# Ten places for expert weights in one buffer, expert loads begun in the mixer, and GpSimd forming the low weight halves

## The diff under test

The tiles `gu0`, `ring`, `slot1`, `xx` and `work` become one buffer `mem` that is laid out by hand. Ten places of 2 MB in it take the expert weights in turn: matrix number 3e + (0, 1, 2) goes to place number mod 10. Five of the loads are issued behind mixer units, once the mixer's products that read the place are done. A further load waits only for the product that read its place ten matrices earlier. The gate and up matrices of an expert may lie at any distance, in either order, and are read by one operand with a stride between them. The expert loops are written out on all engines; in them GpSimd takes its indices straight from the table, with no copy first. Up to expert 6 TensorE issues gate and up of the next expert ahead of hidden transpose and down of this one, afterwards in expert order. The subtraction for the low half of all 38 mixer units moves from VectorE's stream, where it stood between other work, to GpSimd, in unit order.

```diff
+    PLACES = [0, UNIT, X, X + UNIT, X + 2 * UNIT, WEIGHTS + 2 * UNIT, WEIGHTS, WEIGHTS + UNIT, M_HIGH + UNIT, M_HIGH]
+    def place_of(e, what):
+        return number(e, what) % NP
+    def loads_of(e, what):
+        return number(e, what) // NP + 1
...
     @block.sync
+        def load_part(e, what, place):
+            sp.dma_start(part(PLACES[place], UNIT).rearrange("p (h n) -> p h n", h=2), expert_part(e, what)).then_inc(unit_loaded[place], 16)
+
+        PRELOADED_BEHIND = {
+            ("branch", 2, 0): [(0, GATE, ("branch", NJ - 1, 3))],
+            ("branch", 2, 1): [(0, UP, ("branch", NJ - 1, 3))],
+            ("out", 0): [(0, DOWN, ("gate2", 1, 3))],
+            ("out", 1): [(1, GATE, ("gate2", 1, 3))],
+            ("out", 3): [(1, UP, ("branch2", 1, 3))],
+        }
...
-        load_gate_up(1, 1, 0)
+            if units[n] in PRELOADED_BEHIND:
+                for e, what, used in PRELOADED_BEHIND[units[n]]:
+                    sp.wait_ge(product, made[used])
+                    load_part(e, what, place_of(e, what))
+
         sp.wait_ge(product, N_B + NCH)
-        load_down(0, 0)
+        load_part(1, DOWN, place_of(1, DOWN))
         sp.wait_ge(half_rows, 3)
-        load_gate_up(0, 0, 0)
+        load_part(2, GATE, place_of(2, GATE))
         sp.wait_ge(product, N_O)
-        load_gate_up(0, 0, 1)
-        load_gate_up(1, 1, 1)
-        load_down(1, 1)
+        load_part(2, UP, place_of(2, UP))
 
         for c in range(NCH):
             sp.wait_ge(h_scaled, c + 1)
             n = chunk_rows(c)
             sp.dma_start(xn2_dram[c * P:c * P + n], xn2[0:n, c]).then_inc(xn2_stored, 16)
 
-        load_down(2, 2)
         sp.wait_ge(xn2_stored, 16 * NCH)
+        load_part(2, DOWN, place_of(2, DOWN))
         for c in range(2):
             sp.wait_ge(xg_loaded[c], 16)
-        for m in range(2):
-            load_gate_up(2, 2, m)
-
-        def load_expert(e, s, after):
-
-            sp.wait_ge(gu_done, after)
-            for m in range(2):
-                load_gate_up(e, s, m)
-            sp.wait_ge(dn_done, after)
-            load_down(e, s)
-
-        for s in range(2):
-            load_expert(3 + s, s, 1 + s)
-        sp.wait_ge(dn_done, 3)
+        load_part(3, GATE, place_of(3, GATE))
+        for e in range(3, NE):
+            for what in (GATE, UP, DOWN):
+                n = number(e, what) - NP
+                if n >= 0:
+                    sp.wait_ge(dn_done if n % 3 == DOWN else gu_done, n // 3 + 1)
+                    load_part(e, what, place_of(e, what))
+        sp.wait_ge(dn_done, NE - 3)
         sp.dma_start(final_row, d["final_norm_g"].partition_broadcast(P)).then_inc(norm_rows_loaded, 16)
-        with sp.Fori(0, NE // 2 - 3) as i:
-            for s in range(2):
-                load_expert(2 * i + 5 + s, s, 2 * i + 4 + s)
-        load_expert(NE - 1, 0, NE - 2)
...
     @block.tensor
+        turn_rows_of(0)
+        gate_up_of(0)
+        turn_rows_of(1)
+        for e in range(AHEAD):
+            gate_up_of(e + 1)
+            finish(e)
+            turn_rows_of(e + 2)
+        finish(AHEAD)
+        for e in range(AHEAD + 1, NE):
+            gate_up_of(e)
+            if e + 1 < NE:
+                turn_rows_of(e + 1)
+            finish(e)
...
     @block.vector
-        def low_part(n):
-
-            s, kt = n % 3, depth(units[n])
-            dve.wait_ge(high_ready, n + 1)
-            v.tensor_tensor(w_low[s][:, 0:kt], w_raw[s][:, 0:kt], w_high[s][:, 0:kt].bitcast(F32), ALU.subtract).then_inc(low_ready, 1)
-
...
     @block.gpsimd
+        for n in range(len(units)):
+            s, kt = n % 3, depth(units[n])
+            pool.wait_ge(high_ready, n + 1)
+            g.tensor_tensor(w_low[s][:, 0:kt], w_raw[s][:, 0:kt], w_high[s][:, 0:kt].bitcast(F32), ALU.subtract).then_inc(low_ready, 1)
...
-            g.tensor_copy(idx_now[:, s:s + 1], block_rows[:, bass.ds(e, 1)]).then_inc(gather_idx[s], 1)
-            pool.wait_ge(gather_idx[s], turn + 1)
-            pool.sem_inc(waits_met, 1)
```

More of the change, by code:

```diff
@@ L120, in program @@
     ctx.enter_context(nc.allow_non_contiguous_dma(reason="block-diagonal corner of the SGU weights"))
[L123 to L129, removed]
+    UNIT = 4 * D
+    SIG, PE_X = 0, KW * T
+    YL = PE_X + (KW * PEXT + 7) // 8 * 8
+    M_HIGH = 2 * UNIT
+    CE_X = YL + 2 * KW * T
+    MID = CE_X + (KW * CEXT + 7) // 8 * 8
+    X = MID + 4736
+    U = X + 2 * KD * T
+    YC = U + KW * T
+    WEIGHTS = YC + KW * T
+    LATE = WEIGHTS + 3 * UNIT
+    STEP_W = LATE + 2 * KW * P
+    MEM = STEP_W + 1792
+    assert M_HIGH + KD * T <= MID and M_HIGH + 2 * UNIT <= X - 1112 and M_HIGH >= YL + KW * T
+    mem_at = next_place()
+    mem = sb("mem", [P, MEM])
     xh = sb("xh", [P, NCH * D])
-    ybr_at = next_place()
-    work = sb("work", [P, 3 * KW * T + 4736])
     cst = sb("cst", [P, NCONST])
-    bias_rows = sb("bias_rows", [P, KW, P])
-    pool_w = sb("pool_w", [P, KW, P])
     param = sb("param", [P, 160])
@@ L162, in program @@
[L162 to L171, removed]
@@ L181, in program, with part, rows_of @@
[L181 to L185, removed]
+    def part(first, n):
+        return mem[:, first:first + n]
+    def rows_of(first, q, n):
+        return part(first, q * n).rearrange("p (q t) -> p q t", t=n)
@@ new lines, in program @@
+    w_raw = [over(f"w_raw{s}", [P, KD, 256], F32, mem_at, WEIGHTS + s * UNIT) for s in range(3)]
+    w_low = [over(f"w_low{s}", [P, KD, 256], F32R, mem_at, WEIGHTS + s * UNIT) for s in range(3)]
+    w_high = [over(f"w_high{s}", [P, KD, 256], F32R, mem_at, WEIGHTS + s * UNIT + UNIT // 2) for s in range(3)]
+    x_high = over("x_high", [P, KD, T], F32R, mem_at, X)
+    x_low = over("x_low", [P, KD, T], F32R, mem_at, X + KD * T)
+    y_high = [over(f"y_high{b}", [P, KW, T], F32R, mem_at, first) for b, first in enumerate((PE_X, SIG, U))]
@@ new lines, in program @@
+    y_low = [over(f"y_low{b}", [P, KW, T], F32R, mem_at, first) for b, first in enumerate((YL, YL + KW * T, YC))]
+    m_high = over("m_high", [P, KD, T], F32R, mem_at, M_HIGH)
+    m_low = over("m_low", [P, KD, T], F32R, mem_at, MID)
+    glu_sig = rows_of(SIG, KW, T)
+    pext = rows_of(PE_X, KW, PEXT)
+    u = rows_of(U, KW, T)
+    cext = rows_of(CE_X, KW, CEXT)
+    step_w = mem[0:NS, STEP_W:STEP_W + KW * NS].rearrange("p (h s) -> p h s", s=NS)
+    bias_rows = rows_of(LATE, KW, P)
+    pool_w = rows_of(LATE + KW * P, KW, P)
@@ L203, in program @@
     junk = mid[:, 4 * W + 2 * P:4 * W + 2 * P + D]
[L204 to L220, removed]
@@ L223, in program @@
[L223 to L229, removed]
+    yb, yc = rows_of(YL + KW * T, KW, T), rows_of(YC, KW, T)
@@ new lines, in program, with take, scratch @@
+    sgu_rows = part(YL + KW * T, 2 * W).rearrange("p (a n) -> p a n", n=W)
+    wsT = rows_of(YL + KW * T + (KW - 1) * T, KW, P)
+    states = part(YL, 4 * W).rearrange("p (a n) -> p a n", n=W)
+    SPARE = [(M_HIGH + 2 * UNIT, X), (X + 3 * UNIT, WEIGHTS), (LATE, MEM)]
+    at = [first for first, _ in SPARE]
+    def take(area, n):
+        first = at[area]
+        at[area] += n
+        assert at[area] <= SPARE[area][1]
+        return first
+    def scratch(area, *shape):
+        v = part(take(area, int(np.prod(shape))), int(np.prod(shape)))
+        return v.rearrange("p (a b) -> p a b", b=shape[1]) if len(shape) == 2 else v
@@ new lines, in program, with number @@
+    yo = [scratch(2, W) for s in range(2)]
+    xg = [scratch(2, W) for s in range(2)]
+    hT = [scratch(2, 2, P) for s in range(2)]
+    xgT = [scratch(0, 4, P) for s in range(2)]
+    sig = [scratch(1, 256) for s in range(2)]
+    hid = [scratch(1, 256), scratch(2, 256)]
+    at = [first for first, _ in SPARE]
+    PLACES = [0, UNIT, X, X + UNIT, X + 2 * UNIT, WEIGHTS + 2 * UNIT, WEIGHTS, WEIGHTS + UNIT, M_HIGH + UNIT, M_HIGH]
+    GATE, UP, DOWN = range(3)
+    NP = len(PLACES)
+    def number(e, what):
+        return 3 * e + what
@@ new lines, in place_of, with unit, pair_columns @@
+    def place_of(e, what):
+        return number(e, what) % NP
+    def loads_of(e, what):
+        return number(e, what) // NP + 1
+    spare_places = [n % NP for n in range(3 * NE - NP, 3 * NE)]
+    def unit(place, lines):
+        return part(PLACES[place], UNIT).rearrange("p (k n) -> p k n", k=lines)
+    def pair_columns(places, k, first):
+        low, high = sorted(PLACES[place] for place in places)
+        columns = mem[:, low + k * DE + first:][:, 0:256]
+        return bass.AP(columns.tensor, columns.offset, [columns.ap[0], (high - low, 2), (1, 256)])
@@ L231, in program, with gate_up_places, gate_half, up_half @@
+    def gate_up_places(e):
+        return place_of(e, GATE), place_of(e, UP)
+    def gate_half(places):
+        return slice(0, 256) if PLACES[places[0]] < PLACES[places[1]] else slice(256, 512)
+    def up_half(places):
+        return slice(256, 512) if PLACES[places[0]] < PLACES[places[1]] else slice(0, 256)
+    final_row = part(PLACES[spare_places[0]], D)
```

(141 more changed lines are left out.)

140 lines of the change are left out of this document (40 added, 100 removed).

## What the kernel has to compute

```python
h = xn @ w_in                      # 1024 -> 5632: pool, sgu u/v, glu a/b, three gates
merged = ga * (ya @ wb_pool) + gb * (yb @ wb_sgu) + gc * (yc @ wb_conv)
x = x + merged @ w_out
# mixture: coarse top-1 of 4 groups, then top-2 of 8 experts in the group
def expert_block(args):
    tok_b, gate_b, e = args
    xb = x_pad[tok_b]
    hb = jax.nn.silu(xb @ w_gate_e[e]) * (xb @ w_up_e[e])      # 1024 -> 512
    return (hb @ w_down_e[e]) * gate_b[:, None]                # 512 -> 1024
y_prompt, y_sample = rms_norm(x + y)
```

## The kernel as it stood

| what | value |
|---|---|
| median of three runs | 1017.57 us |
| the profiled execution, its time and its span | 1016.67 us, 1014.8 us |
| mean granted TensorE clock | 0.954 |
| TensorE busy | 847.5 us, 84% |
| VectorE busy / ScalarE busy / GpSimd busy | 353.5 / 201.0 / 79.9 us |
| TensorE busy in 25 to 350 us | 324.57 of 325 us |
| VectorE busy in 25 to 350 us | 231.96 of 325 us |
| TensorE's wait for VectorE at L689 (first output product) | 7.2 us, once |
| 2 MB expert loads issued before 497 us, at | 414.95, 428.69, 443.91, 458.07, 458.48, 458.99, 475.73 us |
| next issues, loads at each | 497.43 (2), 506.03 (2), 519.13 (3), 532.23 (1), 547.36 (2), 553.61 (1), 560.62 (2) us |
| DMA busy share, GB/s in 500 to 520, 520 to 540, 540 to 560 us | 0.99, 412; 1.01, 406; 0.80, 315 |
| bytes of GpSimd's own DMA queue (rows gathered and scattered) | 8.93 MB |
| chain that ended last | PE 63%, DMA 27%, DVE 5% |

### Its profile

How to read it: one execution, slowest core, us unless ns; L and a number is a source line. 1 busy time by engine, 2 the same in 40 slices (tenths; PEclk the granted TensorE clock), 3 DMA queues, 4 the chain that set the end, 5 groups by cost and what they waited for, 6 DMA issues and landing times.

```text
span 1014.8 us, 13052 instructions
## 1 busy us (share of the span) xinstructions
PE 847.5 (84%) x5203; PEld 579.0 (57%) x5203; DVE 353.5 (35%) x511; ACT 201.0 (20%) x300; POOL 79.9 (8%) x136
## 2 busy tenths in 40 slices
PE   3999999999999997995598887878788777787860
PEld 2999999999999997992233323222222222222220
DVE  3277686899567536216300000000000000000007
ACT  6321333222214323215001110000000000000003
POOL 0000000000000000000102111111111011110100
PEclk9999999999999998998699999999999999999995
DMA  9322221213311315439598999999999999999936
GB/s 305 82 84 84 83 84 54 84 43 116 113 63 64 104 43 203 147 154 358 208 401 338 421 420 420 420 419 419 421 419 421 419 421 421 419 421 420 419 130 260
DMA packets 73654, 261.93 MB, mean 258 GB/s; under 512 B 8999, under 2 KB 42947, under 8 KB 48480
## 3 DMA queue, kind: packets, MB, share of 16 engines
q1 hardware_dynamic: 68496, 252.44, 63.3%
q0 software_dynamic: 5120, 8.93, 2.4%
HBM read 256.08 MB, written 13.74 MB: 266 GB/s over the span
## 4 chain that ended last, share of the span: by engine, by line
PE 63%; DMA 27%; DVE 5%; issue 2%; ACT 2%; SPq 1%; DVEq 0%; POOLq 0%; POOL 0%; ACTq 0%
PE ps L654 30%; DMA gu<-in_w_up_e 25%; PE ps L897 15%; PE ps L689 9%; PE ps L918 4%; PE ps L622 1%; PE ps L783 1%; PE ps L886 1%; SPq L540 1%; DVE xh L1617 1%; DVE xh L1624 1%; PE ps L908 0%; DVE xh L1616 0%; PE ps L849 0%; PE ps L836 0%
## 5 line engine op out<-in xcount | busy, mean ns | idle before, releaser
L1580 DVE TENSOR_TENSOR work<-ps,ffn_cols 128x512 f32<-128x512 f32 x32 | 22.1, 692 | 442.3 <-PE ps L886 442.3
L654 PE MATMUL ps<-x_high,w_high 128*128 128x272 f32 x640 | 174.1, 290 | 0.0
L654 PE MATMUL ps<-x_low,w_high 128*128 128x272 f32 x640 | 173.3, 290 | 0.0
L897 PE MATMUL ps<-gu,work 128*64 128x512 f32 x512 | 118.6, 617 | 18.4 <-DMA gu<-in_w_up_e 15.8
L654 PE MATMUL ps<-x_high,w_low 128*128 128x272 f32 x640 | 132.9, 289 | 0.0
L897 PE MATMUL ps<-slot,work 128*64 128x512 f32 x480 | 111.3, 618 | 22.6 <-issue 21.8
L654 PEld LDWEIGHTS ps<-x_low,w_high 128*128 128x128 f32 x640 | 121.1, 189 | 0.1
L654 PEld LDWEIGHTS ps<-x_high,w_high 128*128 128x128 f32 x640 | 121.0, 189 | 0.1
L654 PEld LDWEIGHTS ps<-x_high,w_low 128*128 128x128 f32 x640 | 100.5, 189 | 0.0
L897 PEld LDWEIGHTS ps<-gu,work 128*64 128x64 f32 x512 | 38.1, 142 | 97.9 <-issue 96.5
L897 PEld LDWEIGHTS ps<-slot,work 128*64 128x64 f32 x480 | 40.0, 141 | 92.8 <-issue 91.8
(11 more groups left out here) (238 smaller groups left out, 950.7 us busy)
## 6 DMA issues: line engine op xcount, KB each, us to landing
ring<-in_w_down_e SPq DMA_DIRECT2D x16, 2048.0 KB, 22.5
gu<-in_w_gate_e SPq DMA_DIRECT2D x16, 2048.0 KB, 17.1
gu<-in_w_up_e SPq DMA_DIRECT2D x16, 2048.0 KB, 23.4
slot<-in_w_gate_e SPq DMA_DIRECT2D x15, 2048.0 KB, 17.1
slot<-in_w_up_e SPq DMA_DIRECT2D x15, 2048.0 KB, 23.4
slot<-in_w_down_e SPq DMA_DIRECT2D x15, 2048.0 KB, 21.8
w_raw<-in_w_in SPq DMA_DIRECT2D x22, 1024.0 KB, 5.1
w_raw<-in_w_out SPq DMA_DIRECT2D x4, 1024.0 KB, 4.9
```

Source lines behind the costliest of these rows:

```text
L654: last = pe.matmul(ps[:, 2 * r + half, 0:HT], w[:, k, c * P:(c + 1) * P], part[:, k, half * HT:(half + 1) * HT], start=(k == 0 and len(par ...
L897: last = pe.matmul(ps[g * CAP:(g + 1) * CAP, 2 + s].rearrange("p (m f) -> p m f", m=2), xgT[s][:, k % 4, (k // 4) * CAP:(k // 4 + 1) * CAP ...
L1580: v.tensor_tensor(xgT[s].rearrange("p c (h m) -> p c h m", h=2), ps[:, s].rearrange("p (c h m) -> p c h m", c=4, h=2), wide(ffn_cols[:].re ...
```

## Forecast, written ahead of the run

TensorE was taken to bound the kernel up to about 460 us, transfers from 497 us. 497 + 458 + 7 = 962 us for the last matrix, 7 us earlier, plus a tail of about 47 us: 1009.5 us, range 1001 to 1019.

## On the chip

The kernel now needs 1.1% less time.

| | before | after |
|---|---|---|
| median | 1017.24 us (4 runs) | 1005.86 us (4 runs, 1005.24 to 1006.38) |
| ratio to before | | 0.9887, 95% interval 0.9870 to 0.9904 |
| profiled execution, time and span | 1016.67, 1014.8 us | 1005.24, 1003.4 us |
| mean granted clock of TensorE | 0.954 | 0.956 |
| VectorE / GpSimd busy | 353.5 / 79.9 us | 338.3 / 251.4 us |

The kernel is 1.1% faster. The tail behind the last gate and up product is the same, so the whole gain is made before it: 2 us up to the gather, and 9.3 us between the gather and the last expert.

A forecast was written before the change was run, and what follows sets the result against it.

The forecast's parts named there:

- the transfers set the end and TensorE's pace does not: Expert loop from 497 us on: transfers set the time, DMA engines fully busy at 416 GB/s, TensorE only 333 of 415 us.
- the tail at 47 us: End of the kernel, after the last expert matrix lands (969 us before, 962 us after): an unchanged stretch of about 47 us.
- nine matrices instead of seven are in by the gather: Expert loads at 497 us: 87 matrices and the rows left, 458 us of transfer, against 89 and 468 us before.
- the hold of the later loads: Expert loads before the change: about 4 us lost before the issue at 547.36 us, because only two sets rotate.
- the gaps cost 4 us before and 7 us after: Load queue behind 497 us: about 4 us lost before the change, 4 plus 3 us after it.
- the pause that the prediction named: Load queue before the change: about 4 us lost ahead of the issue at 547.36 us.
- the two gaps that it forecast at 4 and 3 us: Queue runs dry 4 us before first gate and up is done (506 us), 3 us before first down is (519 us).
- the queue stands idle from about 482 us while routing runs: Load queue before the change: idle from about 482 to 497 us during routing, at 149 GB/s.
- relief of VectorE: Mixer: VectorE 67 us lighter, but only the single 7.2 us wait ahead of the output products shrinks, by perhaps 1 us.
- GpSimd takes about twice VectorE's 2.29 us for a unit: Mixer subtractions: GpSimd needs about twice VectorE's 2.29 us each, an estimate, with some 10 us available per unit.
- GpSimd and VectorE might hold each other up until the mixer grows by 15 us: Strongest way to a slower kernel: buffer reads delay taps and merges, TensorE waits, end at 1025 us; slower had chance 0.15.
- writing the loops out saves nothing: Expert loops: writing them out saves nothing, since no engine's issue sets the pace.

## Afterwards

### Why the prediction came out right, and where it was off

The change made the kernel 11.4 us faster (1017.2 to 1005.9 us). It was forecast 8 us faster, at 1009.5 us with a range of 1001 to 1019 us. The main cause is as argued: the expert weights are paced by their transfers at 419 GB/s, and they are through earlier. Two things bring that about. The ring of ten places lets the later loads follow without a hold: with the ring, but only seven matrices loaded ahead as before the change, the kernel took 1009.7 us, so 7.5 of the 11.4 us came without any further matrix ahead (in the first 100 us behind the gather the transfers then lost 1.7 us of time, in place of 7.8 before). And two more of the 96 matrices of 2 MB are in when routing ends, nine instead of seven, 10 us of transfer: they brought the other 3.9 us. One place fewer, nine instead of ten, took back 4.9 us (1010.8 us). With nine ahead, but the loads held from expert 5 on until the products of the expert before were done, the kernel took 1020.6 us, slower than the kernel before. This last hold is harder than the one of before, because TensorE's order of products is changed as well; so it shows that a held queue gives back what early matrices won, and not how the 11.4 us divide.

The change can be accounted for in all eight kernels. Take the time of the gather, which is the first load behind it; add the bytes left then (matrices not yet issued, and 8.93 MB of rows) at 419 GB/s; and add the time lost up to 600 us, which is the window's length less its GB/s over 419. The last expert's gate and up product should begin there. "Loads held" means held from expert 5 on as above. With nine places no load follows the gather at once, and 495.6 us is where its window was begun, 0.6 us before its first gate and up product:

| kernel | gather | bytes left | lost | sum | measured | median |
|---|---|---|---|---|---|---|
| before | 497.4 | 89: 466.8 us | 7.8 | 972.0 | 971.6 | 1017.2 |
| after | 495.4 | 87: 456.8 us | 8.7 | 960.9 | 960.3 | 1005.9 |
| low halves back on VectorE | 497.8 | 456.8 | 10.0 | 964.5 | 964.2 | 1007.5 |
| first five loads together at 429 us | 496.4 | 456.8 | 9.1 | 962.3 | 961.9 | 1007.1 |
| seven ahead | 496.6 | 466.8 | 1.7 | 965.1 | 964.7 | 1009.7 |
| nine places | 495.6 | 456.8 | 14.5 | 966.8 | 966.3 | 1010.8 |
| seven ahead, loads held | 494.6 | 466.8 | 12.8 | 974.2 | 972.6 | 1019.3 |
| nine ahead, loads held | 495.3 | 456.8 | 23.0 | 975.0 | 973.6 | 1020.6 |

All columns but the last are of the profiled execution. Its time was 1.9 us above the median with the low halves back on VectorE, and 1.6 and 1.8 us below it in the two kernels with loads held. The sums come within 0.6 us of the measured start in the six other kernels and within 1.6 us in the two with loads held. But this is bookkeeping behind the event: the lost time is read from the same trace, and the count includes the last down matrix, of which a part still lands after that start. It shows that bytes and lost transfer time account for the stretch from the gather to the last expert: of the 11.3 us between before and after, 2.0 are the gather, 10.0 the bytes, and 0.9 go back as lost time. How much would be lost was for the prediction to say.

Step by step:

- That the transfers set the end and TensorE's pace does not: right. They ran at 419 to 420 GB/s from 600 us on in every kernel, and the tail behind the last gate and up product stayed at 43 us. The prediction put the tail at 47 us and the moment that it hangs on at 969 us before the change; the last gate and up product began at 971.6 us. The tail was too long by about what the gaps of before were too short, so the two came out at the right total.
- That nine matrices instead of seven are in by the gather, worth 10 us of transfer, less 7 us in which the full ring leaves the queue empty: right. With the ring of ten places the two cost 3.9 us when they were held back, since the gap behind the gather (8.7 us lost) then closed to 1.7 us. What was wrong was to put the hold of the later loads beside it as a term of its own, of 4 us. With the later loads held, the two matrices were worth nothing (1019.3 us with seven ahead, 1020.6 us with nine, intervals overlapping): the queue lost 23.0 us with nine ahead and 12.8 us with seven, and the difference is just the 10 us of the two matrices.
- That the gaps cost 4 us before and 7 us after: undersized, above all for before. Over the first 100 us behind the gather they were 7.8 and 8.7 us. Of the 7.8 us, 4.9 lie between 532.2 and 560 us, around the pause that the prediction named, and the rest at the gather and around 520 us. Of the 8.7 us, 3.8 and 3.1 are the two gaps that it forecast at 4 and 3 us, and 1.8 lie between 517.6 and 530.7 us, where it had the queue full. The two errors nearly cancel in their difference, which was forecast as 3 us and is 0.9 us; those 2 us are the larger part of the miss of 3.4 us. That the forecast came as close as it did is in part luck.
- That the queue stands idle from about 482 us while routing runs: misread. The seventh matrix was still landing until about 486 us, and only from there to 497 us did next to nothing move. Nothing in the sum rests on it.
- That relief of VectorE shortens the single wait ahead of the output products by perhaps 1 us: mis-sized. The wait went from 7.2 us to 4.2 and 1.6 us, and the gather came 2 us earlier. With the subtractions put back on VectorE the gather came 2.4 us later and the kernel took 1007.5 us, 1.7 us more, with overlapping intervals. Among the six kernels with the subtractions on GpSimd the gather spreads over 2 us (494.6 to 496.6 us), so the size of this term is known only to about a microsecond.
- That GpSimd takes about twice VectorE's 2.29 us for a unit: right. It took 4.6 us undisturbed and 5.2 us on average. The Trainium skill (GPSIMD Engine Reference, 3.1 Elementwise — side-by-side cycle accounting) gives 4497 ns on GpSimd against 2293 ns on VectorE for an elementwise addition of two tensors with 2048 fp32 elements. The trace agrees for the subtraction: 4.6 against 2.29 us.
- That GpSimd and VectorE might hold each other up until the mixer grows by 15 us: the blocking came, the growth did not. VectorE lost 74.1 us of subtractions and its busy time fell by only 15.2 us, so 59 us came back as longer instructions (with the subtractions put back on VectorE its taps took 80.7 us again and its busy time was 353.9 us); yet TensorE's idle time for it between 25 and 350 us rose by 0.7 us alone. VectorE had 93 us of idle time there before.
- That writing the loops out saves nothing: nothing speaks against it, but it isn't shown by itself. With written-out loops and the loads held the kernel was slower than before. The changed order of TensorE up to expert 6, the stride between gate and up, and the indices taken without a copy were not tried by themselves either, so what each gives or costs stays open; the accounting above leaves room for them only through the gather and the lost time.
- Beginning the loads behind mixer units, at 316 us, is not what brings the gain: with those five issued together at 429 us the kernel took 1007.1 us, 1.2 us more, with overlapping intervals. What counts is which have landed when the experts begin, and the 67 us from there to the gather were enough for that.

### What to carry to other kernels

Where transfers pace a loop, count two things: the bytes that are still to come when the loop begins, and the time in which the queue is empty after that. Loads begun early are worth their transfer time only as far as free places let the next loads follow at once: two matrices of 10 us brought 3.9 us here, and nothing where an empty queue a few turns later took it back. Before moving work to GpSimd to relieve VectorE, look at what VectorE does at the same time: the relief can come back as blocking, and it matters only where another engine waits.

### What the runs showed of the hardware

GpSimd and VectorE blocked each other for whole instructions rather than sharing. In the kernel after, VectorE's timeline has an operation that takes 0.72 us when it is alone, and 4.34 us otherwise:

```profile
385.02 0.72 DVE L1467 TENSOR_TENSOR m_low<-mem,m_high 128x544 fp32r<-128x544 f32 x1 [0.72 <-ACT m_high L1152]
...
388.04 4.34 DVE L1467 TENSOR_TENSOR m_low<-mem,m_high 128x544 fp32r<-128x544 f32 x1 [0.71 <-ACT m_high L1152]
...
397.31 4.28 DVE L1467 TENSOR_TENSOR m_low<-mem,m_high 128x544 fp32r<-128x544 f32 x1 [0.71 <-ACT m_high L1152]
```

GpSimd's timeline in the same stretch:

```profile
386.88 4.91 POOL L1667 TENSOR_TENSOR w_low<-w_raw,w_high 128x2048 fp32r<-128x2048 f32 x1 [12.28 <-ACT w_high L1003]
396.32 4.67 POOL L1667 TENSOR_TENSOR w_low<-w_raw,w_high 128x2048 fp32r<-128x2048 f32 x1 [4.53 <-ACT w_high L1003]
```

The long ones start while GpSimd's subtraction is under way and end 0.6 us after it (392.38 against 391.79 us, and 401.59 against 400.99 us). An operation with one input from PSUM (`ps`) and only one from the buffer keeps its 0.72 us under such a subtraction:

```profile
197.22 4.60 POOL L1667 TENSOR_TENSOR w_low<-w_raw,w_high 128x2048 fp32r<-128x2048 f32 x1 [11.64 <-ACT w_high L1003]
199.67 0.72 DVE L1410 TENSOR_TENSOR xh<-ps,xh 128x544 f32<-128x544 f32 x1 [2.28 <-PE ps L685]
```

The second of the long ones is the one for which the output product waited 1.6 us, so here the move took back part of what it gave. The Trainium skill (SBUF — State Buffer, Who interferes with whom) says that a VectorE instruction with two SBUF inputs and a GpSimd instruction that reads SBUF lock each other out for the whole instruction, whichever starts first. The trace agrees, with 4.34 us in place of 0.72.

It goes the other way too. A subtraction of half the size (128x1024) took 2.38 us at the least, and this one of GpSimd's timeline 8.73 us, behind a row of VectorE's taps that lasted until 223.9 us and an operation with two buffer inputs that lasted until 225.8 us:

```profile
204.07 19.83 DVE L1293 SCALAR_TENSOR_TENSOR mem<-mem,param 128x512 f32<-128x512 f32 x20
219.32 8.73 POOL L1667 TENSOR_TENSOR w_low<-w_raw,w_high 128x1024 fp32r<-128x1024 f32 x1 [7.90 <-ACT w_high L1003]
223.82 1.97 DVE L1307 TENSOR_TENSOR xh<-mem,param 128x992 f32<-128x992 f32 x1
```

From 225.8 us to its end are 2.3 us, about its undisturbed length. So here GpSimd didn't get its turn between VectorE instructions that followed each other closely; the longest of the 38 took 11.8 us. It isn't always so. Another subtraction began in the middle of a row of taps and came in between two of them:

```profile
153.66 15.04 DVE L1293 SCALAR_TENSOR_TENSOR mem<-mem,param 128x512 f32<-128x512 f32 x16
154.51 5.02 POOL L1667 TENSOR_TENSOR w_low<-w_raw,w_high 128x2048 fp32r<-128x2048 f32 x1 [7.83 <-ACT w_high L1003]
```

It took 5.02 us, little more than undisturbed, and the sixteen taps took 15.04 us, where twelve without such an interruption took 8.03 us. What decides between the two cases stays open. TensorE waited for a low half only once, for 0.9 us; the three rotating buffers let the units be made ahead of their products.
